# A hybrid decoder layer on eight cores: norm roots on GpSimd, RG-LRU functions in pairs, six SwiGLU banks, a down projection that ends by token tile

## The chip, the cores and the metric

The kernel runs on all 8 cores of one Trainium2 chip. Each core computes one sequence of the batch of 8 with all weights, and no core talks to another. The metric is the device time of the slowest core in microseconds (us); lower is better.

## The reference, cut to what matters

One layer on x of 8 x 2048 x 1024 (f32). `rms_norm(x, g)` is x / sqrt(mean(x²) + 1e-6) · g, row by row.

```
h = rms_norm(x, g_mix);  z = h @ w_in + b_in             # 1024 -> 512 + 1024 + 1024 + 1024
y_a = s5_mixer(u_a)        # 32 groups: input product, diagonal complex recurrence over time,
                           # output product, gelu, z * sigmoid(z @ w_glu + b)
y_b = rglru_mixer(u_b)     # causal conv of width 4 -> xc; r, i = sigmoid of block products of xc;
                           # log_a = -8 r softplus(-lambda); a = exp(log_a)
                           # bx = sqrt(1 - exp(2 log_a)) * i * xc;  h_t = a h_(t-1) + bx
merged = sigmoid(gate_a) * (y_a @ w_a) + sigmoid(gate_b) * (y_b @ w_b)
x = x + merged @ w_o
h2 = rms_norm(x, g_ffn)
x = x + (silu(h2 @ w_gate) * (h2 @ w_up)) @ w_down       # 1024 -> 2816 -> 1024 (SwiGLU)
gate_p = sigmoid(rms_norm(x, g_ple_gate) @ w_ple_gate + b)
e = rms_norm(p @ w_ple, g_ple)                            # p: 256 wide, an input
x = x + gate_p * e;  out = rms_norm(x, g_final)
```

## The kernel before, in words

Each core walks its 2048 rows as NB = 4 blocks of TB = 512 columns (channels lie on the partitions); where a row norm is taken, a block is four token tiles of 128 rows. `order()` (lines 40 to 170) writes one list of steps for the whole run, by hand, as tuples (kind, block, i, j). Each engine's program goes through this list and issues what it has to do for a step, so the list is the order of work on every queue; semaphores tie the queues together. There is no planner with costs.

Per block b the list holds these stages:

- **Merge**, eight steps `mg`: gate products ga and gb (8 matmuls each), pa (4) and pb (8). ScalarE evicts the gates with Tanh, VectorE multiplies and adds (lines 1175 to 1182).
- **w_o**, four steps `wo`, one a token tile: 16 matmuls into two PSUM banks, added to the residual `x_res` by VectorE (line 1188). Behind it the norm of each tile: `ns` (ScalarE squares with a row sum, line 872, then Sqrt, line 874; VectorE reciprocal, line 1194, and scaling to `xnf`, line 1201) and `nt` (TensorE turns the tile, 8 transposes, line 618; ScalarE evicts it).
- **SwiGLU**, 22 steps `ffm` of 16 matmuls (gate 8, up 8), and one step later `ffe`: Silu on ScalarE into one of four `ftmp` buffers, product with the up bank on VectorE into `hid` (line 1205).
- **Down projection**, steps `dnm`: two column halves, and in each six slabs of up to four rows of `hid`; each slab goes through all four token tiles, so all four accumulations end with the sixth slab (line 734). `dne` adds them to `x_res` (line 1210).
- **PLE** (per-layer embedding): the norm of each token tile as above (`ns`, `nt`), `pe` (the product of p, 4 matmuls, line 747; two squares, line 893, and Sqrt, line 895), `pa` (scaling, line 1230), `pg` (gate product, 18 matmuls, lines 756 and 757; Tanh), `px` (lines 1237 and 1241), `pf` (final norm: square, line 911, Sqrt, line 913, reciprocal, line 1248, scaling, line 1250, and the store).

Beside these (`beside()`) the list holds the recurrences of block b + 1 and the input norm of block b + 2: `xl` (load x), `xs` (square, Sqrt, scaling), `xt` (turn), `ua` and `ub` (products with w_in), S5 steps `sx..` and `sy..` with `bi` and `bo` (a DMA round trip through DRAM that regroups rows), `glm` and `gle` (w_glu), and RG-LRU steps for eight channel tiles: `lc` (conv on VectorE), `ri` (two matmuls; two Tanh; two Exp, lines 836 and 837), `ld` (VectorE; Sqrt on ScalarE, line 841), `le` (VectorE product, scan, line 1100, and a copy to `A3` on GpSimd, line 578). In blocks 0 to 2 one channel tile passes about every three `ffm` steps. ScalarE holds one set of functions at a time; a change of set shows as ACT_TABLE_LOAD.

Weights come as f32 from DRAM in slabs, cast to bf16 into a ring of NSLOT = 9 slots (`slab_table`, and `issue` at line 514, on the GpSimd queue). A slot is filled again at the step that last uses it: GpSimd's in-order queue waits there for TensorE. PSUM has eight banks (`bank_table`): 0 and 1 for S5, 2 and 3 in turn for the other scan products, 4 to 7 in turn for the rest, so two pairs of SwiGLU banks.

```python
                elif kind == "ffe":                       # ScalarE, line 878
                    if i >= 4:
                        e.wait_ge(*drain_of(("fu", b, i - 4)))
                    evict(("fg", b, i), F(i % 4), bank_of(("fg", b, i)), AF.Silu)
```

## Time and profile before

| | |
|---|---|
| time, median of 3 runs | 1536.05 us (1535.62, 1536.05, 1538.97) |
| span of the profiled execution, slowest core (core 7) | 1537.6 us |
| spans of the eight cores | 1518.8 to 1537.6 us |
| mean granted TensorE clock, core 7 | 0.852 |
| busy: TensorE, VectorE, ScalarE, GpSimd | 1097.2, 711.1, 657.1, 224.0 us |
| chain that ended last | PE 45%, DVE 14%, ACT 13%, issue 12%, DMA 10% |
| moved by DMA | 174.4 MB; weight queue 53.2% and the other 9.5% of 16 engines' span |

The own time of the profiled execution is its span and what lies around it. It is not listed apart from the runs; the longest run shown, 1538.97 us, is 1.4 us above the span, the median 1.5 us below it. Engines: PE is TensorE, DVE VectorE, ACT ScalarE, POOL GpSimd, SP the queue for other DMAs. PEclk is the granted TensorE clock, with 1.0 as 2.4 GHz and 0.5 as 1.2 GHz.

### The profile page before, as it was taken

Reading aid. Unit: us, or ns where it says so; the run is one execution under the profiler, and the core shown is the slowest. Engines: PE = TensorE matmul, PEld = TensorE weight load, DVE = VectorE, ACT = ScalarE, POOL = GpSimd, SP = SyncE. Lnnn points to the kernel's source line nnn. Section 1 sums busy time; section 2 is a strip of 40 time slices with the busy share of each in tenths; the row PEclk is TensorE's granted clock in tenths of the full one; section 3 lists DMA queues with packets and bytes.
Section 4 is the critical chain, followed back from the end, with each engine's and each line's share of the span. In section 5 each row is a group of like instructions: output and inputs, shape, how many; then the busy total and the mean of one; then the engine's idle time right before and its main releaser. Section 6 shows DMA issues by size and latency. Waiting matters only on the chain.

```text
span 1537.6 us, 17632 instructions; the slowest of 8 cores (1518.8 to 1537.6 us)
## 1 busy us (share of the span) xinstructions
PE 1097.2 (71%) x5440; PEld 486.3 (32%) x5440; DVE 711.1 (46%) x1154; ACT 657.1 (43%) x938; POOL 224.0 (15%) x337
## 2 busy tenths in 40 slices
PE   0321534876995896988487987997587959789965
PEld 0100312332442342433233432443233423344431
DVE  4485383326755235755344325664363045232125
ACT  2421542525555447226366346145365064131036
POOL 2047001110121110110111101121011101111100
PEclk9655755997897998987799998997799979999977
DMA  9400302995655794995547784977465819999831
GB/s 180 92 14 1 61 14 51 188 161 95 96 87 93 145 167 88 205 172 97 92 81 138 137 152 89 216 133 132 68 108 87 142 24 180 193 158 152 127 64 55
DMA packets 87579, 174.41 MB, mean 113 GB/s; under 512 B 41088, under 2 KB 45248, under 8 KB 87488
## 3 DMA queue, kind: packets, MB, share of 16 engines
q0 software_dynamic: 38672, 132.24, 53.2%
q1 hardware_dynamic: 48816, 41.04, 9.5%
q8 instruction: 47, 0.77, 0.2%
q14 instruction: 44, 0.36, 0.1%
HBM read 292.88 MB, written 12.58 MB: 199 GB/s over the span
## 4 chain that ended last, share of the span: by engine, by line
PE 45%; DVE 14%; ACT 13%; issue 12%; DMA 10%; POOL 3%; SPq 2%; DVEq 1%; ACTq 0%; POOLq 0%
PE ps L611 27%; PE ps L734 10%; DMA slot<-wall 4%; ACT L765 2%; PE ps L714 2%; DMA dtab<-s5d 2%; DMA w<-u_rows 2%; ACT xnf L872 1%; PE ps L685 1%; ACT L836 1%; ACT ftmp L765 1%; PE ps L756 1%; DVE hm L1100 1%; DVE lcx L1083 1%; DVE ftmp L1237 1%
## 5 line engine op out<-in xcount | busy, mean ns | idle before, releaser
L611 PE MATMUL ps<-h,slot 128*128 128x512 bf16 x1408 | 345.0, 406 | 62.4 <-ACT ftmp L765 56.2
L524 POOL DMA_DIRECT2D slot<-wall x260 | 138.2, 534 | 1023.1 <-PE ps L611 696.7
L611 PE MATMUL ps<-hm,slot 128*128 128x512 bf16 x896 | 234.4, 413 | 67.5 <-ACT hm L765 42.6
L611 PEld LDWEIGHTS ps<-h,slot 128*128 128x128 bf16 x1408 | 142.8, 103 | 260.2 <-issue 121.5
L1205 DVE TENSOR_TENSOR hid<-ftmp,ps 128x512 bf16<-128x512 f32 x88 | 60.4, 686 | 254.0 <-ACT ftmp L765 174.0
L734 PE MATMUL ps<-slot,hid 128*128 128x512 bf16 x704 | 154.1, 379 | 0.0
L611 PEld LDWEIGHTS ps<-hm,slot 128*128 128x128 bf16 x896 | 91.6, 104 | 191.9 <-issue 105.6
L765 ACT ACT_TABLE_LOAD x72 | 92.4, 1283 | 77.3 <-POOL A L578 45.5
L765 ACT ACTIVATE ftmp<-ps 128x512 f32<-128x512 f32 x120 | 69.5, 596 | 79.5 <-PE ps L611 77.5
L765 ACT ACTIVATE ftmp<-ps,hcol 128x512 f32<-128x512 f32 x64 | 43.1, 687 | 120.5 <-PE ps L611 120.4
L734 PEld LDWEIGHTS ps<-slot,hid 128*128 128x128 bf16 x704 | 68.5, 98 | 81.4 <-issue 0.5
L1180 DVE SCALAR_TENSOR_TENSOR ftmp<-ftmp,ps 128x512 f32<-128x512 f32 x64 | 43.4, 686 | 101.7 <-PE ps L611 91.7
L872 ACT ACTIVATE xnf<-x_res 128x1024 bf16<-128x1024 f32 x32 | 33.7, 1054 | 109.3 <-PE ps L734 78.1
L765 ACT ACTIVATE hm<-ps,hcol 128x512 f32<-128x512 f32 x64 | 40.6, 686 | 92.9 <-PE ps L638 86.3
L1083 DVE SCALAR_TENSOR_TENSOR lcx<-a2r,colp_sb,lcx 128x512 f32<-128x512 bf16 (+1 forms) x96 | 74.9, 780 | 10.4
L714 PE MATMUL ps<-slot,hid 128*128 128x512 bf16 x256 | 61.0, 393 | 18.1 <-DMA slot<-wall 10.3
L638 PE MATMUL ps<-lcx,wr_sb 128*128 128x512 bf16 x32 | 14.3, 448 | 82.0 <-DVE lcx L1083 82.0
L1210 DVE TENSOR_TENSOR x_res<-x_res,ps 128x512 f32<-128x512 f32 x32 | 20.9, 683 | 112.0 <-PE ps L734 112.0
L756 PE MATMUL ps<-slot,h 128*128 128x512 bf16 x256 | 72.5, 435 | 0.0
L841 ACT ACT_TABLE_LOAD x29 | 37.2, 1283 | 75.4 <-DVE hm L1092 75.3
L618 PE MATMUL ps<-ident_bf,xnf 128*128 128x128 bf16 x256 | 24.8, 257 | 57.1 <-DVE xnf L1201 57.1
L611 PE MATMUL ps<-w,w_glu_sb 128*128 128x512 bf16 x64 | 22.5, 519 | 57.0 <-DMA w<-z_rows 57.0
(168 smaller groups left out, 1420.0 us busy)
## 6 DMA issues: line engine op xcount, KB each, us to landing
slot<-wall POOLq DMA_DIRECT2D x220, 512.0 KB, 7.2
slot<-wall POOLq DMA_DIRECT2D x32, 384.0 KB, 13.9
...
```

The lines of the kernel that those rows point to most:

```text
L524: e.dma_start(out=slots[n % NSLOT][:, 0:size], in_=src[:, 0:size]).then_inc(dslab[n % NSLOT], 16)
L611: mm = e.matmul(bank, lhsT=w[:, c0 + k * step:c0 + k * step + 128], rhs=rhs(k), start=(k == 0), stop=(k == kt - 1))
L618: mm = e.transpose(out=bank[:, k * 128:(k + 1) * 128], in_=src[:, k * 128:(k + 1) * 128], identity=ident_bf[:])
L714: mm = e.matmul(bank, lhsT=blk(hid, k)[:, i * 128:(i + 1) * 128], rhs=w[:, (k % 4) * 512:(k % 4 + 1) * 512], start=(k == 0), stop=(k == 7))
L734: mm = e.matmul(bank, lhsT=blk(hid, k)[:, tt * 128:(tt + 1) * 128], rhs=w[:, (k % 4) * 512:(k % 4 + 1) * 512], start=(k == 0), stop=(k == 21))
L756: e.matmul(bank, lhsT=blk(h2, k)[:, i * 128:(i + 1) * 128], rhs=w[:, (k % 4) * 512:(k % 4 + 1) * 512], start=(k == 0), stop=False)
L765: e.activation(out=out, in_=in_, func=func, **kw).then_inc(drained[at[group][0]], 1)
L841: e.activation(out=lru_buf(b, 3), in_=lru_buf(b, 3), func=AF.Sqrt, bias=one_col, scale=1.0).then_inc(lru_a, 1)
L872: e.activation(out=xnf[:, (j % 2) * D:(j % 2 + 1) * D], in_=xr_tile(j), func=AF.Square, accum_out=stat[:, w:w + 1]).then_inc(ns_a, 1)
L1083: e.scalar_tensor_tensor(out=acc if k < 3 else xcb[i % 2], in0=ub[:, k:k + TB], scalar=col(C_CONVW + 8 * k + i), in1=acc, op0=ALU.mult, op ...
L1180: e.scalar_tensor_tensor(out=t, in0=t, scalar=1.0, in1=bank_of((name, b, i)), op0=ALU.add, op1=ALU.mult).then_inc(drained[at[(name, b, i)] ...
L1205: e.tensor_tensor(out=blk(hid, i), in0=F(i % 4), in1=bank_of(("fu", b, i)), op=ALU.mult).then_inc(drained[at[("fu", b, i)][0]], 1)
```

## The change

One diff changes these parts:

1. **Norm roots.** The four kinds of norm (`xq`, `nq`, `pq`, `fq`) leave only the square with row sum on ScalarE. GpSimd makes the reciprocal root of the 128 x 1 column in two instructions (multiply and add, then power -0.5). The Sqrt on ScalarE and the reciprocal on VectorE go, and so do the memsets of `stat`.
2. **RG-LRU in pairs.** For two channel tiles ScalarE runs Exp, Exp, Relu, Relu, Exp, Exp, Sqrt, Sqrt in one step `lg`. VectorE's min/multiply (line 1092) becomes the Relu. Buffers of the second tile lie in `ftmp`, so SwiGLU has two Silu buffers in place of four, and the gates of the merge move to `hid`.
3. **PSUM banks.** SwiGLU pairs go in turn through banks 2 to 7 (three pairs), scan products through 0 and 1 meanwhile. `wo`, `pe` and `pg` take two neighbouring banks, evicted by one instruction of 1024 columns. The Tanh of `pg` stays in PSUM.
4. **First SwiGLU columns by token halves.** `ffh` computes columns 0 to 2 for token tiles 0 and 1 (48 matmuls of 256 columns), then, after the transposes of tiles 2 and 3, the other half.
5. **Down projection.** In each half three slabs go through all token tiles as before; the last three (rows 12 to 21) go tile by tile (`dnt`, 10 matmuls each), so tile 0 ends 30 matmuls before tile 3.
6. **Order.** The list is rewritten: RG-LRU of block b + 1 starts in the merge stage (`lc` 0 at M5, `ri` 0 at M7, `lg` 0 after the first `wo`); `glm` and `gle` lie in the down projection for all blocks; the last final norm of a block lies in the next block's first merge step; `x_res` loads at merge step 3 for blocks 1 to 3. A slab is issued two steps later in GpSimd's program. Merge slabs are packed anew (14 of 512 KB in place of 8 of 512 KB and 8 of 384 KB).

```diff
+            def root(ready, c):                                    # GpSimd
+                e.wait_ge(*ready)
+                e.tensor_scalar(out=rcol[:, c:c + 1], in0=stat[:, c:c + 1], scalar1=1.0 / D, scalar2=EPS, op0=ALU.mult, op1=ALU.add).then_inc(root_p, 1)
+                e.wait_ge(root_p, 2 * roots[steps[n]] + 1)
+                e.tensor_tensor(out=rcol[:, c:c + 1], in0=rcol[:, c:c + 1], in1=half_col, op=ALU.pow).then_inc(root_p, 1)
...
-                    e.activation(out=rcol[:, w:w + 1], in_=stat[:, w:w + 1], func=AF.Sqrt, bias=eps_col, scale=1.0 / D).then_inc(ns_a, 1)
-                    e.reciprocal(out=r, in_=r).then_inc(ns_v, 1)
...
+                elif kind == "lg":                                 # ScalarE
+                    for m in tiles:
+                        e.wait_ge(*drain_of(("r", b, m)))
+                        e.activation(out=lru_buf(b, m, 2), in_=lru_buf(b, m, 0), func=AF.Exp, bias=dcol[:, 8 + m:9 + m], scale=dcol[:, 8 + m:9 + m]).then_inc(lru_a, 1)
+                    for k, m in enumerate(tiles):
+                        e.wait_ge(lru_a, v0 + 1 + k)
+                        e.activation(out=lru_buf(b, m, 2), in_=lru_buf(b, m, 2), func=AF.Relu, bias=one_col, scale=-1.0).then_inc(lru_a, 1)
+                    for m in tiles:
+                        e.activation(out=lru_buf(b, m, 0), in_=lru_buf(b, m, 0), func=AF.Exp, bias=dcol[:, m:m + 1], scale=dcol[:, m:m + 1]).then_inc(lru_a, 1)
+                    for k, m in enumerate(tiles):
+                        e.wait_ge(lru_a, v0 + 3 + k)
+                        e.activation(out=lru_buf(b, m, 2), in_=lru_buf(b, m, 2), func=AF.Sqrt).then_inc(lru_a, 1)
...
-                    if i >= 4:
-                        e.wait_ge(*drain_of(("fu", b, i - 4)))
-                    evict(("fg", b, i), F(i % 4), bank_of(("fg", b, i)), AF.Silu)
+                    if i >= 2:
+                        e.wait_ge(*drain_of(("fu", b, i - 2)))
+                    evict(("fg", b, i), F(i % 2), bank_of(("fg", b, i)), AF.Silu)
...
+            if kind in ("fg", "fu"):                               # bank_table
+                return 2 + (2 * g[2]) % 6 + (kind == "fu"), 1
...
+                elif kind == "dnt":                                # TensorE
+                    for k in range(12, 22):
+                        mm = e.matmul(bank, lhsT=blk(hid, k)[:, j * 128:(j + 1) * 128], rhs=w[:, (k % 4) * 512:(k % 4 + 1) * 512], start=False, stop=(k == 21))
...
-        issue_at.setdefault(dn_steps[end - 1] if isinstance(end, int) else step_of[end], []).append(n)
+        issue_at.setdefault((dn_steps[end - 1] if isinstance(end, int) else step_of[end]) + 2, []).append(n)
...
+            plan(n, (... ("M5", (("ub", 0), ("ub", 1), ("lc", 0))), ("M6", (("lc", 1),)), ("M7", (("ub", 2), ("ub", 3), ("ri", 0))),
+                     ("W0", (("ri", 1), ("lg", 0))), ("W1", (("lt", 0), ("lt", 1))), ("W3", (("le", 0),)), ...
+                     ("F5", (("ri", 2), ("ub", 4))), ("F6", (("ri", 3), ("lt", 2), ("lt", 3), ...)), ("F7", (("lg", 1), ("ub", 5), ("lc", 4), ...)),
+                     ("F8", (("lc", 5), ...)), ("F9", (... ("le", 1), ...)), ...   # lg 2 at F12, lg 3 at F17
+        for kind, i in (("pa", 0), ("nt", 0), ("nt", 1), ("ns", 2), ("pg", 0), ("ns", 3), ("nt", 2), ("pe", 1), ("pq", 1), ("px", 0), ("pg", 1), ("gm", 0), ("pa", 1), ("fq", 0), ("nt", 3),
+                        ("pf", 0), ("pe", 2), ("pq", 2), ("px", 1), ("pg", 2), ("pa", 2), ("fq", 1), ("pf", 1), ("pe", 3), ("pq", 3), ("px", 2), ("pg", 3), ("pa", 3), ("fq", 2), ("pf", 2), ("px", 3)):
```

M0 to M7, W0 to W3, F3 to F21, D0 to D12 and P0 to P3 name the places beside the merge, w_o, SwiGLU, down and PLE steps.

## Rows read from the trace of the kernel before

**Rows 1.** Busy time by stretch: start:end, length, busy of each engine, clock, DMA.

```profile
core 7: us, PE busy (x) PEld busy (x) DVE busy (x) ACT busy (x) POOL busy (x), PEclk, DMA share, GB/s
0.00:384.00 384.00, 165.13 (x1096) 77.48 (x1097) 200.49 (x323) 145.28 (x196) 78.58 (x77) 0.73 0.45 86
384.00:523.00 139.00, 112.97 (x506) 49.10 (x505) 77.61 (x132) 77.10 (x95) 20.69 (x34) 0.86 0.59 98
562.00:721.00 159.00, 129.12 (x674) 57.97 (x671) 94.90 (x162) 76.34 (x123) 19.15 (x34) 0.88 0.80 148
721.00:860.00 139.00, 102.29 (x413) 42.21 (x414) 58.19 (x95) 74.67 (x92) 18.51 (x32) 0.87 0.55 94
860.00:898.00 38.00, 38.00 (x201) 18.08 (x200) 8.80 (x14) 9.82 (x16) 5.80 (x11) 1.00 1.01 169
898.00:1052.60 154.60, 128.03 (x679) 57.46 (x676) 94.80 (x161) 76.92 (x124) 19.61 (x35) 0.89 0.79 152
1228.00:1360.60 132.60, 98.49 (x446) 42.55 (x444) 57.67 (x85) 60.42 (x99) 14.47 (x28) 0.89 0.72 135
1360.60:1438.40 77.80, 77.80 (x352) 34.89 (x353) 14.45 (x21) 14.44 (x23) 11.08 (x21) 0.98 0.95 152
1475.40:1537.60 62.20, 31.73 (x126) 12.55 (x124) 30.34 (x44) 37.33 (x65) 0.00 (x0) 0.73 0.09 35
```

**Rows 2.** Timeline of ScalarE in block 1's SwiGLU, one channel tile's table loads.

```profile
824.63 1.28 ACT L836 ACT_TABLE_LOAD   x1
825.93 0.81 ACT L836 ACTIVATE hm<-hm,dcol 128x512 f32<-128x512 f32 x1
827.47 1.28 ACT L765 ACT_TABLE_LOAD   x1
831.24 1.28 ACT L841 ACT_TABLE_LOAD   x1 [1.88 <-DVE hm L1092]
833.27 1.28 ACT L765 ACT_TABLE_LOAD   x1
```

**Rows 3.** Timeline of TensorE in the same stretch.

```profile
829.50 3.61 PE L611 MATMUL ps<-h,slot 128*128 128x512 bf16 x16 [2.59 <-ACT ftmp L765]
835.31 5.30 PE L611 MATMUL ps<-h,slot 128*128 128x512 bf16 x16 [2.19 <-ACT ftmp L765]
```

**Rows 4.** Groups of instructions by shape: busy us, mean ns of one, idle before.

```profile
L1100 DVE TENSOR_TENSOR_SCAN hm<-hm,carry_lru 128x512 f32<-128x512 f32 x32 | 43.0, 1343 | 3.4
L872 ACT ACTIVATE xnf<-x_res 128x1024 bf16<-128x1024 f32 x32 | 33.7, 1054 | 109.3 <-PE ps L734 78.1 <-DVE x_res L1210 17.1 <-DVE x_res L1188 14.1
L841 ACT ACTIVATE hm<-hm,cst 128x512 f32<-128x512 f32 x32 | 23.2, 724 | 5.9 <-DVE hm L1092 5.5
L1237 DVE SCALAR_TENSOR_TENSOR ftmp<-ftmp 128x1024 f32<-128x1024 f32 x16 | 19.6, 1225 | 2.5 <-issue 1.1 <-DVE ftmp L1230 0.7
L874 ACT ACTIVATE rcol<-stat,cst 128x1 f32<-128x1 f32 x32 | 9.5, 297 | 2.2
L567 POOL TENSOR_SCALAR s_out<-h 128x1024 bf16<-128x1024 f32 x2 | 6.0, 3000 | 0.3 <-POOL h L564 0.3
L571 POOL MEMSET m8T<- 128x16 f32 x1 | 0.1, 125 | 0.1
```

**Rows 5.** Timelines of VectorE, TensorE around the first `wo`, and TensorE in PLE.

```profile
130.88 3.18 DVE L1100 TENSOR_TENSOR_SCAN hm<-hm,carry_lru 128x512 f32<-128x512 f32 x1
...
336.74 2.75 PE L714 MATMUL ps<-slot,hid 128*128 128x512 bf16 x12 [1.95 <-DVE hid L1182]
347.54 1.87 PE L714 MATMUL ps<-slot,hid 128*128 128x512 bf16 x4 [8.06 <-DMA slot<-wall]
...
940.85 1.67 PE L747 MATMUL ps<-slot 128*128 128x512 bf16 x4 [3.07 <-DVE ftmp L1230]
```

**Rows 6.** DMA of block 1's PLE to block 2's merge: busy tenths in 40 slices.

```profile
DMA  9999299230000040999999999999999999999799
```

**Rows 7.** DMA queue of the slabs, whole run: packets, MB, share of 16 engines.

```profile
q0 software_dynamic: 38672, 132.24, 53.2%
```

More of the change, by code:

```diff
@@ L170, in order @@
+        if n == NB:
+            add("fq", b, 3)
+            add("pf", b, 3)
     return out
@@ L1224, in dve @@
                         e.wait_ge(*drain_of(("fu", b, 21)))
[L1225 to L1230 removed]
+                    if k > 0:
+                        e.wait_ge(px_v, k)
```

717 lines of the change are left out of this document (362 added, 355 removed), and 24 rows, old and new, of tables (at, out, s).

## The prediction, on record before the result

> **What bounds the kernel now.** Read the table of stretches first [rows 1]. In the down projection TensorE is busy for all 38 us of 860 to 898 at clock 1.00: 176 matmuls at 0.216 us, which is TensorE's pace here. Block 3's SwiGLU has nothing beside it and takes 77.8 us. The same 22 columns in blocks 0 to 2, with the recurrences of the next block beside them, take 139 us each, with TensorE busy for 102 to 113 and VectorE for 58 to 78 (block 2 repeats block 1). What fills the rest is seen on ScalarE [rows 2]: one channel tile has four table loads of 1.28 us (to Exp, to Silu, to Sqrt, to Silu), and behind Exp and Sqrt the Silu of a SwiGLU column waits. TensorE, two bank pairs ahead, stands 2.59 and 2.19 us for it [rows 3], and the 16 matmuls behind the second gap take 5.30 us instead of 3.61: after a stretch of gaps the granted clock has dropped (mean 0.87 in this stretch), so a gap costs twice. The second loss lies between down projection and the next SwiGLU: 159, 154.6 and 132.6 us, and 62.2 us at the end of block 3 [rows 1]. There each token tile's norm runs through ScalarE, VectorE, TensorE and back, and in PLE the next tile's product waits some 3 us [rows 5]. The third is DMA. While PLE holds its slots nothing moves (the zeros in [rows 6]), then the engines are full to the end of the merge. Slabs take 53.2% of 1537.6 us in all [rows 7], or 818/252 = 3.25 us per 512 KB.
>
> **SwiGLU of blocks 0 to 2.** Per pair of tiles eight loads become three. The run `lg` is 3 x 1.28 + 4 Exp x 0.81 + 2 Relu and 2 Sqrt x 0.72 = 10.0 us in one piece [rows 2, 4]; Relu is not in the trace, between 0.4 (VectorE's part it replaces) and 0.8 (Exp), taken as Sqrt's 0.72. Behind it wait the Silu of the next column, the `ub` eviction and then VectorE's product. Cover: when `lg` starts, TensorE still has half a column and three free pairs, 1.7 + 3 x 3.46 = 12.1 us, where two pairs gave 8.6. So the run is just hidden; with the next Silu and product (0.6 + 0.7) and the hops it is even, and I charge 2 us for each of three runs. TensorE's own work is 77.8 (the columns), 44 other matmuls (9.5: `ub` 4 to 7, `ri` 2 to 7) and one S5 half, at most 7, by what is left of 102.3 busy: 94. Add 6 for the runs and 3 for the transposes of tiles 2 and 3 between the halves of columns 0 to 2: 103 instead of 139, so -36 in block 1 and -36 in block 2. Block 0 has both S5 halves here: 101 + 9 = 110, -29. VectorE has about 85 us of work in it, so this term is the least sure; the bounds are 105 and 125. Two Silu buffers instead of four cost nothing while VectorE follows within a column (0.7 of 3.46 us). Matmuls of 256 columns are not in the trace; at the pace of 512 columns each half costs 0.11 us, at the worst 0.216, and then 96 of them add 10 us a block. I take 0.11, nearest to the 0.10 us of one weight load. In block 3 only the 3 us are new: +3.
>
> **Down projection.** The count of matmuls is the same. `glm` moves in, 16 x 0.216 = 3.5 us; its DMA round trip has from D0 to D4, 11 us. +4 in blocks 0 to 2, 0 in block 3.
>
> **PLE.** Tile 0 ends 30 x 0.216 = 6.5 us before tile 3. Its chain is addition 0.7, square with sum 1.25, root, scaling 1.3 [rows 4], so tiles 0 and 1 are ready when TensorE is, and one transposition and eviction (2 us) are open. Then TensorE's work sets it: 4 x 18 matmuls (15.5), `pe` 2.6, transposes 2.5, `ua` 7 in blocks 0 and 1: 29 us with the first 2, 24 without `ua`. VectorE has four times 5 us beside it. Between two tiles: Tanh 1.1, `px` 2 x 1.23, `pa` 1.3, while TensorE has 3.9 of product and more. The last final norm of a block goes under the next merge.
>
> **Roots.** On the path Sqrt 0.30 and reciprocal 0.16 with their hops, and up to two loads, become two GpSimd instructions with a hop between. Neither the multiply-add nor the power of one column is in the trace. The floor is a memset's 0.13 us, the ceiling 3.0 us, a GpSimd tensor-scalar over 1024 columns [rows 4]; I take 0.5 for each, 1.0 a root, since one column lies near the floor. At the ceiling a root costs 6 us.
>
> **Merge and w_o.** The merge of blocks 1 and 2 has TensorE work of 48.4 (224 matmuls), `ub` 7, S5 7, `ri`: 63. DMA from the time `pe` 3 frees its slots (5 us before PLE ends): 13 slabs and 4 for w_o at 3.25, and some 4 MB at the other queue's rate (9.5% of 1537.6 for 41 MB, 3.6 us per MB) = 70 us. So both give 65 and the 20 us won in PLE stay won, barely. In w_o `lg` 0 (10 us) stands ahead of the four squares: 3.5 + 1.3 + 10 until the first square, then 1.25 + 1 + 1.3 + 0.6 + 1 and the second tile, 22 us from the first w_o matmul to the first half column. Behind `lg` 0 wait the norms, and TensorE for them, about 8 us. From the end of the down projection to SwiGLU: 29 + 65 + 2 (products into `hid`) + 22 = 118, instead of 159 and 154.6: -41 and -36. Block 3: 24, then DMA-bound (11 + 4 slabs 49, other 14, so 59 after PLE), then 18 without recurrences: 101 instead of 132.6, -31. The rows show the same wait of w_o on its slabs, 8.06 us in block 0 [rows 5], and I leave it in.
>
> **Ends.** Stretch 0 to 384: the fill has two RG-LRU pairs and both S5 halves after the constants, some 6 us less; the merge is TensorE's and the input's as before, with 3 us of `ub` more; from the first w_o matmul at 336.7 to SwiGLU took 46 us and takes 22 plus the 8 of the slab, -16. Sum -18. After the last down projection: 24 us of PLE less 2, Tanh 1.1, `px` 2.5, square 1.3, root 1, scaling 1.3, store 3: 32 to 34 instead of 62.2, -28.
>
> **Sum.** -18 - 29 - 36 - 36 - 41 - 36 - 31 + 3 + 12 - 28 = -240. From the span of 1537.6 that is 1297.6; the median of the runs lies 1.5 below the span, so 1296.
>
> **Two rules of the Trainium skill.** ScalarE's instruction after a load starts 1.30 us after the load did, 824.63 to 825.93 [rows 2]. The Trainium skill, ScalarE: Activation LUTs, What ACT_TABLE_LOAD costs, adds to the 1283 ns a drain of some 1380 ns to every change of set; by it `lg` would be an estimated 14 us, longer than its cover, and each of 12 runs would leave 2 to 4 us more. The trace disagrees for this kernel, so the sum goes without it. A scan on VectorE took 3.18 us beside GpSimd's setup work, where the mean is 1.34 [rows 4, 5]. SBUF — State Buffer, Two separate sides, in the Trainium skill says that a GpSimd instruction and a VectorE instruction with two SBUF inputs lock each other out for the whole instruction; by it a root could wait a scan's 1.3 us twice. The trace agrees that they meet. With 2.6 us more on four or five roots a block, the sum would be some 40 us higher, 1336; that lies in the range.
>
> **The rivals.**
> *Stalls stay (30%).* VectorE and ScalarE in order fall behind at `lg`, `le` and the conv, TensorE stands 5 to 8 us at each run, and the clock falls behind each as in [rows 3]. For it: the even cover, block 0's VectorE load. Against: ScalarE loses 20 loads, 26 us, a block. Twelve runs x 5 = 60, and 10 to 20 of slow clock: 1335 to 1400, say 1365.
> *DMA becomes the bound (8%).* Three slots are held to the end of each tail and issues come two steps later. 818 + 146 us of transfer and four PLE holes of 25 us give 1064 as the floor, so it decides only where it meets the merge. If the whole of PLE's gain is given back in the merge (20 x 3) and SwiGLU starts short of slabs (5 x 3): 1370.
> *Slower: the power on GpSimd is slow (6%).* Place: 12 roots in each PLE and 4 in each w_o stage, in one in-order queue, with the slab issues queued behind them. If a root takes P, PLE and w_o grow to 16 P a block in place of 29 + 22; the saving of 240 is gone at 16 P = 51 + 60, P = 7 us. At P = 9, 4 x 16 x 2 more: 1665. For it: the operation is nowhere in the trace and the engine needs 3.0 us for the plain one over 1024 columns. Against: one column.
> *It does not do what it says (2%).* Loads are placed automatically; if Relu or the Tanh between forced its own set, `lg` would keep six to eight loads, and SwiGLU its 139: 1400.
> *Better (8%).* Every run hidden and clock at 1.0 in w_o as well: 1235 to 1250.
>
> **How the numbers follow.** The forecast has 46% with a range of its own of 1255 to 1335. The range 1238 to 1400 leaves out the slow power, the rare ends of the stalls and a part of the better case. What a measurement can tell from no change is about 0.2%, 3 us. Slower by more: 7% (the power, and a rest for a mechanism I do not see); within: 1%; faster: 92%.
>
> **What would show it.** Table loads: 12 a block beside a few in the fill, where the recurrences alone had 32 a block. SwiGLU of blocks 1 and 2 at 100 to 106 us, clock over 0.95; gaps of TensorE behind `ffm` 9, 14 and 19 would show the cover short. PLE at 24 to 29 us with TensorE's gaps under 2 us; a root of two GpSimd instructions under 1.2 us. In w_o a gap of about 8 us behind `lg` 0. Merges at 62 to 68 us with DMA full; 75 would be the DMA rival. I am wrong if SwiGLU stays above 120 us, if GpSimd's power takes over 2 us, or if what PLE gains comes back as DMA waits.

## The result, and the profile after

The changed kernel takes 1470.2 us (median of 4, 1465.1 to 1475.3) where the kernel before takes 1536.1 (median of 3); the ratio is 0.9554, 95% interval 0.9523 to 0.9585. It is faster by some 67 us (66 by the medians, 68 by the ratio), where 240 were forecast, and it lies above the forecast range (1238 to 1400). The chip has a second, slower state, and executions that fell into it are left out of every time given here. The profiled execution has a span of 1467.5 us. First the busy time by stretch, laid at the same places as [rows 1] (start:end, length, busy time of each engine with its instructions, clock, DMA share, GB/s): SwiGLU 0, the end of the down projection to SwiGLU 1 in four pieces (down, PLE, merge, w_o), SwiGLU 1, block 3's SwiGLU and the tail.

```profile
core 1: us, PE busy (x) PEld busy (x) DVE busy (x) ACT busy (x) POOL busy (x), PEclk, DMA share, GB/s
356.60:492.00 135.40, 110.03 (x620) 54.94 (x621) 77.71 (x143) 55.30 (x79) 26.32 (x39) 0.86 0.66 109
492.00:547.00 55.00, 47.53 (x230) 21.31 (x227) 16.00 (x19) 16.36 (x26) 11.34 (x24) 0.94 0.76 149
547.00:588.50 41.50, 32.39 (x149) 13.26 (x148) 18.35 (x16) 17.01 (x26) 10.28 (x21) 0.88 0.43 74
588.50:677.00 88.50, 69.35 (x338) 30.29 (x338) 45.20 (x72) 19.49 (x30) 14.84 (x27) 0.85 0.90 178
677.00:704.40 27.40, 18.02 (x83) 8.26 (x83) 9.78 (x10) 16.12 (x24) 3.96 (x9) 0.88 0.45 85
704.40:816.50 112.10, 97.10 (x541) 48.99 (x542) 61.82 (x111) 52.55 (x74) 24.12 (x37) 0.94 0.71 123
1302.70:1383.50 80.80, 79.02 (x417) 40.96 (x418) 15.66 (x22) 15.09 (x24) 13.06 (x25) 0.98 0.98 160
1422.30:1467.50 45.20, 25.00 (x117) 9.84 (x113) 23.03 (x19) 17.41 (x26) 9.50 (x18) 0.81 0.12 48
```

SwiGLU 1 fell from 139 us to 112.1, the tail from 62.2 to 45.2; but the merge of block 1 takes 88.5 us with the DMA engines 0.90 full, where 65 were forecast. Down, PLE and merge together have grown. From the last down product to the last PLE gate product the kernel before takes 46.2, 47.9 and 46.6 us (blocks 0 to 2) and the changed one 40.8, 38.3 and 31.2; from there to the first w_o product 71.3, 70.4 and 59.0 became 89.2, 84.8 and 69.6. PLE gained 5, 10 and 15 us and the merge lost 18, 14 and 11. The whole in one table, in us, with the forecast's own terms beside it. "Down to w_o" runs from the first down matmul of a block to the first w_o matmul of the next:

| | to first w_o | w_o 0, 1, 2, 3 | SwiGLU 0, 1, 2, 3 | down to w_o, 0, 1, 2 | down 3 to end | sum |
|---|---|---|---|---|---|---|
| before | 337 | 47, 40, 34, 26 | 139, 139, 138, 78 | 157, 158, 144 | 99 | 1537 |
| forecast | 335 | 31, 22, 22, 18 | 110, 103, 103, 81 | 138, 138, 125 | 71 | 1297 |
| after | 328 | 28, 27, 27, 20 | 135, 112, 112, 81 | 185, 178, 149 | 84 | 1467 |

Next what TensorE waited for in the changed kernel (engine, tile and line that wait <- what ended the wait: us in total, times, longest). Five rows are shown; waits for the conv and its Tanh (61.2, 48.1 and 39.9 us) lie mostly in the start of the run, before the first w_o, as in the kernel before.

```profile
PE ps L761 <- DVE s_bf L1226: 55.2, 6, 15.0
PE ps L690 <- DMA slot<-wall: 47.0, 9, 13.5
PE ps L690 <- DMA w<-z_rows: 29.4, 4, 14.0
PE ps L803 <- ACT h L857: 20.5, 8, 3.4
PE ps L717 <- DVE stmp L1190: 7.6, 1, 7.6
```

The same view of the kernel before:

```profile
PE ps L611 <- ACT ftmp L765: 63.3, 29, 6.0
PE ps L618 <- DVE xnf L1201: 57.1, 19, 6.0
PE ps L611 <- DMA w<-z_rows: 57.0, 4, 15.7
PE ps L714 <- DMA slot<-wall: 10.3, 3, 8.1
```

The wait that the change aimed at, for the Silu (ftmp), is gone: 63.3 us became 0.2. Two others took its place. The S5 products (L761) wait 55.2 us for their state `s_bf` (27.0 of it in the start, the rest in the SwiGLUs), where the same products of the kernel before waited 16.1 us under another name (stmp). And TensorE waits for slabs 51 us in all instead of 18. Over all releasers its idle time fell from 427 to 381 us only, its busy time from 1097 to 1072.

How the first new wait comes about is read from timelines of the changed kernel around `lg` 3, the last run in block 0's SwiGLU (start, us, engine, line, operation). ScalarE:

```profile
460.68 1.28 ACT L927 ACT_TABLE_LOAD   x1
461.98 0.81 ACT L927 ACTIVATE hm<-hm,dcol 128x512 f32<-128x512 f32 x1
463.40 0.71 ACT L930 ACTIVATE hm<-hm,cst 128x512 f32<-128x512 f32 x1
466.15 1.28 ACT L935 ACT_TABLE_LOAD   x1
468.61 1.28 ACT L857 ACT_TABLE_LOAD   x1
469.90 1.08 ACT L857 ACTIVATE ftmp<-ps 128x512 f32<-128x512 f32 x2
```

VectorE in the same time:

```profile
463.88 0.68 DVE L1220 TENSOR_TENSOR stmp<-stmp,cosT 128x512 f32<-128x512 f32 x1
470.67 0.69 DVE L1271 TENSOR_TENSOR hid<-ftmp,ps 128x512 bf16<-128x512 f32 x1 [6.11 <-ACT ftmp L857]
471.28 0.20 DVE L1223 COPY s_bf<-s_bf 128x16 bf16<-128x16 bf16 x1
472.19 0.69 DVE L1226 TENSOR_TENSOR s_bf<-stmp 128x512 bf16<-128x512 f32 x1
```

And TensorE, here and at the first gate of the merge of block 1:

```profile
473.23 0.21 PE L761 MATMUL ps<-w,s_near 128*128 128x64 bf16 x1 [7.29 <-DVE s_bf L1226]
...
602.70 1.86 PE L690 MATMUL ps<-w,slot 128*128 128x512 bf16 x4 [12.09 <-DMA slot<-wall]
606.38 1.86 PE L690 MATMUL ps<-hm,slot 128*128 128x512 bf16 x4 [1.81 <-DMA slot<-wall]
```

The paired run holds ScalarE from 460.68 to the Silu at 469.90, 9.2 us (forecast 10.0). TensorE's columns are covered by their six banks. But VectorE is in order: its next step is the column's product (L1271), which needs that Silu, and behind it stand three short S5 steps (L1223 to L1226) that need nothing of ScalarE. They end at 472.9 instead of about 466, and TensorE, which has the S5 products next in its order, stands 7.29 us. The cover was reckoned for one consumer of the run; the loss came through a second queue behind it.

The 7.61 us wait in the same SwiGLU has the same root. It stands before `ri` 6 (VectorE's row, then TensorE's):

```profile
451.57 0.68 DVE L1190 TENSOR_TENSOR stmp<-ps,sinT 128x512 f32<-128x512 f32 x1
452.39 0.59 PE L717 MATMUL ps<-lcx,wr_sb 128*128 128x512 bf16 x1 [7.61 <-DVE stmp L1190]
```

In the SwiGLU the scan products now have banks 0 and 1 alone, which S5 uses too. So `ri` 6 waits until VectorE has read the second S5 half out of its bank (L1190), and VectorE comes to that only after the product that had waited 5.76 us for `lg` 2, a conv and two scans.

### The profile page after: what moved, and what is told of

It is laid out like the page before. It is cut to its first block, busy times and chain, and to the rows that moved or that the text cites. A ratio compares the mean times of both kernels' runs of the same rounds, so it can differ in the third digit from the quotient of the medians.

```text
span 1467.5 us, 17633 instructions; the slowest of 8 cores (1436.9 to 1467.5 us)
## 1 busy us (share of the span) xinstructions
PE 1072.0 (73%) x5632; PEld 499.9 (34%) x5632; DVE 675.4 (46%) x983; ACT 500.3 (34%) x732; POOL 305.1 (21%) x489
## 4 chain that ended last, share of the span: by engine, by line
PE 47%; DVE 14%; DMA 13%; issue 12%; ACT 10%; POOL 2%; SPq 1%; DVEq 0%; ACTq 0%; POOLq 0%
PE ps L690 26%; DMA slot<-wall 6%; PE ps L848 4%; PE ps L803 3%; PE ps L791 3%; PE ps L828 3%; PE ps L818 2%; DVE lcx L1151 2%; DMA dtab<-s5d 2%; PE ps L764 2%; DMA z_rows<-w 2%; DMA stmp<-x 1%; PE ps L761 1%; DVE x_res L1013 1%; ACT L935 1%
## 5 line engine op out<-in xcount | busy, mean ns | idle before, releaser
L690 PE MATMUL ps<-h,slot 128*128 128x512 bf16 x1216 | 279.0, 390 | 0.2 <-ACT ftmp L857 0.2
L690 PEld LDWEIGHTS ps<-h,slot 128*128 128x128 bf16 x1216 | 120.9, 100 | 149.9 <-issue 15.6
L1271 DVE TENSOR_TENSOR hid<-ftmp,ps 128x512 bf16<-128x512 f32 x88 | 59.9, 684 | 194.7 <-ACT ftmp L857 102.0
L1251 DVE SCALAR_TENSOR_TENSOR hid<-hid,ps 128x512 f32<-128x512 f32 x64 | 43.3, 684 | 140.0 <-PE ps L690 138.5
L857 ACT ACTIVATE hid<-ps,hcol 128x512 f32<-128x512 f32 x64 | 43.8, 686 | 169.5 <-PE ps L690 169.5
L717 PE MATMUL ps<-lcx,wr_sb 128*128 128x512 bf16 x32 | 13.7, 429 | 116.2 <-DVE lcx L1151 61.2
L599 POOL TENSOR_SCALAR rcol<-stat 128x1 f32<-128x1 f32 x80 | 22.9, 286 | 342.4 <-ACT xnf L967 125.0
L857 ACT ACTIVATE ftmp<-ps 128x512 f32<-128x512 f32 x88 | 51.1, 595 | 113.6 <-PE ps L690 105.0
L818 PE MATMUL ps<-slot,hid 128*128 128x512 bf16 x384 | 84.5, 379 | 0.0
L1151 DVE SCALAR_TENSOR_TENSOR lcx<-a2r,colp_sb,lcx 128x512 f32<-128x512 bf16 (+1 forms) x96 | 77.6, 808 | 10.3
L828 PE MATMUL ps<-slot,hid 128*128 128x512 bf16 x320 | 75.0, 389 | 0.0
L690 PE MATMUL ps<-A,slot 128*128 128x512 bf16 x256 | 64.2, 396 | 13.9 <-DMA slot<-wall 13.9
L791 PE MATMUL ps<-slot,hid 128*128 128x512 bf16 x256 | 67.6, 428 | 6.5 <-DMA slot<-wall 4.3
L761 PE MATMUL ps<-w,s_near 128*128 128x64 bf16 x128 | 29.1, 228 | 55.2 <-DVE s_bf L1226 55.2
L803 PE MATMUL ps<-h,slot 128*128 128x256 bf16 x384 | 46.5, 285 | 20.5 <-ACT h L857 20.5
```

The costliest lines, as they stand in the source:

```text
L690: mm = e.matmul(bank, lhsT=w[:, c0 + k * step:c0 + k * step + 128], rhs=rhs(k), start=(k == 0), stop=(k == kt - 1))
L761: e.matmul(dst, lhsT=s5_near[:, grp * 128:(grp + 1) * 128], rhs=U[:, grp * NCH:(grp + 1) * NCH], start=True, stop=False)
L791: mm = e.matmul(bank[:, hf * 512:(hf + 1) * 512], lhsT=blk(hid, k)[:, i * 128:(i + 1) * 128], rhs=w[:, (k % 4) * 512:(k % 4 + 1) * 512], s ...
L803: mm = e.matmul(bank[:, i * 256:(i + 1) * 256], lhsT=w[:, q * 1024 + k * 128:q * 1024 + (k + 1) * 128], rhs=blk(h2, k)[:, i * 256:(i + 1) ...
L818: mm = e.matmul(bank, lhsT=blk(hid, k)[:, tt * 128:(tt + 1) * 128], rhs=w[:, (k % 4) * 512:(k % 4 + 1) * 512], start=(k == 0), stop=False)
L828: mm = e.matmul(bank, lhsT=blk(hid, k)[:, j * 128:(j + 1) * 128], rhs=w[:, (k % 4) * 512:(k % 4 + 1) * 512], start=False, stop=(k == 21))
```

## The experiments

All edits are to the changed kernel unless it says otherwise. Ratios are to the kernel before, timed on the same chip, with 95% intervals.

**A quarter of the weight bytes, after and before.** In both kernels:

```diff
+                full = size
+                if size <= held.get(n % NSLOT, 0):
+                    size = size // 4
+                held[n % NSLOT] = max(full, held.get(n % NSLOT, 0))
                 e.dma_start(out=slots[n % NSLOT][:, 0:size], in_=src[:, 0:size]).then_inc(dslab[n % NSLOT], 16)
```

> The changed kernel, but each weight slab that goes into a buffer that has already held as large a one carries a quarter of its columns (the output is not the reference's): about the same instructions, a quarter of the weight bytes. Theory 'transfers' (what the gate stage won is handed back in the merge, where the DMA share is 0.90 to 0.94 and TensorE waits up to 12.09 us for a slab): the merges of blocks 1, 2, 3 fall from 88.5, 83.9, 69.3 us to some 65, 65, 56, so 1400 us, ratio to before 0.91. Rival 'VectorE order' (the missing gain sits in the SwiGLU and the down projection, where the S5 input waits behind the RG-LRU run of 10 us): the merges keep most of their length, 1450 us or more, ratio 0.94 to 0.955.

> The kernel before with the same cut of the weight slabs to a quarter (the output is not the reference's). Its TensorE waits for slabs are 57 us (w<-z_rows, partly the RG-LRU transfers) and little else. Theory 'transfers': the kernel before gains less by light slabs than the changed one, 20 to 40 us (1500 to 1515, ratio 0.975 to 0.985), since its SwiGLU waits for ScalarE hide the transfers; the change is then worth 100 us or more with light slabs against 67 with full ones. Rival: both gain the same, and the change is worth 67 us with or without.

After: 1383.1 us, ratio 0.8994 (0.8977 to 0.9011). Before: 1507.5, 0.9804 (0.9782 to 0.9825). With full slabs the change is worth 67 us, with light ones 124. So transfers cost the changed kernel 87 us and the kernel before 30. The stretch from the first down matmul to the next w_o falls from 185, 178, 149 to 155, 157, 125 us; the SwiGLUs stay at 135, 112, 112. In the kernel before the same stretches stay where they were (159.6, 158.2 against 157.4, 158.4), though its DMA engines are just as full in the merge (busy share 1.01 and 183 GB/s from 605 to 680.6 us). Its stretch moves 25.0 MB in 157 us, the changed one 27.0 MB; in the forecast's 138 us that would be 196 GB/s throughout, an estimate above the rate that full engines moved there. That TensorE's waits for norms gave the transfers their time in the kernel before is the likely reading; it was not tested by itself. From the first `pe` product of block 1 to w_o, and from the last down product to w_o, in the light kernel:

```profile
815.30:932.00 116.70, 103.91 (x520) 45.53 (x519) 64.35 (x88) 40.10 (x61) 29.05 (x52) 0.93 0.41 85
821.00:932.00 111.00, 98.21 (x488) 42.66 (x486) 61.45 (x85) 36.58 (x55) 26.03 (x47) 0.92 0.41 84
```

With full slabs the first of the two takes 130.3 us with TensorE busy for 106.1. And a wait still costs more than itself, as in [rows 3]: the eight products behind it take 3.57 us instead of 1.89 (light kernel, the same merge):

```profile
867.17 3.57 PE L696 MATMUL ps<-A,slot 128*128 128x512 bf16 x8 [3.98 <-DMA slot<-wall]
...
874.18 1.89 PE L696 MATMUL ps<-hm,slot 128*128 128x512 bf16 x8
```

So even with light slabs PLE and merge take 111 us with TensorE busy for 98; they were forecast at 96 in all.

**Which slabs, and how many bytes.** The cut above with the condition that the slab is one of the merge's (`ga`, `pa`, `gb`, `pb`), with the opposite condition, and for all slabs with `// 2` for `// 4`:

> The changed kernel with a quarter of the columns in the merge's slabs only (14 of some 63 a block; the output is not the reference's). Theory 'the bytes of the merge meet the merge' (DMA share 0.90 to 0.94 there, 0.43 in PLE): nearly all of the 87 us that light slabs gave comes back, 1390 to 1405, ratio 0.905 to 0.915. Rival 'the slabs are late all along' (DN, w_o, first SwiGLU columns): under half of it, 1430 or more, ratio 0.93 and up.

> The reverse: every slab but the merge's has a quarter of its columns (the output is not the reference's). By 'the bytes of the merge' it gives back little, the down projections' 7 us and a part of w_o's: 1435 to 1455, ratio 0.933 to 0.947. By 'late all along' it gives most: under 1420.

> All slabs with half of their columns (the output is not the reference's). If the cost of the full ones is the bytes over a bound (needs of 178 to 182 GB/s in the merge against some 180 moved), half of the bytes lies well under it and gives nearly the whole 87 us: 1385 to 1395, ratio 0.90 to 0.907. If it grows with every byte (contention with the other loads and with the engines), half of it: 1420 to 1430, ratio 0.925 to 0.93.

Merge's alone: 1421.7 us, 0.9228 (0.9190 to 0.9267), 49 us less. All but the merge's: 1431.3, 0.9297 (0.9252 to 0.9342), 39 us less. Neither theory had it: 22% of the slabs (14 of some 63 a block) carry just over half of the cost, the rest lies with slabs loaded around them, and 49 + 39 = 88 is the whole. Half the bytes everywhere gives 71 of the 87 us (1399.0, 0.9078, 0.9038 to 0.9119): nearer to a bound that is passed than to a price for each byte. DMA queues of the merge of block 1 in the changed kernel (588.5 to 677; packets, MB, share of 16 engines):

```profile
q0 software_dynamic: 2716, 9.88, 67.9%
q1 hardware_dynamic: 4432, 5.83, 21.7%
slot<-wall POOLq DMA_DIRECT2D x21, 512.0 KB, 12.9
```

The forecast had 17 slabs and 4 MB after `pe` 3, 70 us. In this stretch alone 21 issues go out, 9.9 MB (18.8 slabs) land on this queue and 5.8 MB on the other. By the shares above they hold all 16 engines for 60 and 19 us, 79 of the 88.5.

**Is the issue late, the ring short, or the other queue in the way?** Issue at the step that frees the buffer:

```diff
-        issue_at.setdefault((dn_steps[end - 1] if isinstance(end, int) else step_of[end]) + 2, []).append(n)
+        issue_at.setdefault((dn_steps[end - 1] if isinstance(end, int) else step_of[end]) + 0, []).append(n)
```

> The changed kernel with GpSimd issuing each weight slab at the step that frees its buffer, instead of two steps later. In the changed kernel three slabs whose buffers are free by the end of the down projection (547 us) go out together at 556.59, behind the roots of the PLE norms, and the DMA share of the PLE stretch is 0.43. Theory 'late issue' (the transfers are short in the merge because the queue stood idle in PLE): DN to merge of blocks 0, 1, 2 fall by 8 to 15 us each, 1440 us, ratio 0.935. Rival 'bandwidth' (the bytes of the merge alone take its time, 178 GB/s): 0.950 to 0.957. Third: the roots now wait behind the slab issues' own waits and the norms come later, ratio above 0.957.

1479.9 us, 0.9604 (0.9549 to 0.9659): no gain. But GpSimd's timeline of the edited kernel (its core 1) shows that the edit hardly reached the slabs it was meant for:

```profile
555.47 0.19 POOL L599 TENSOR_SCALAR rcol<-stat 128x1 f32<-128x1 f32 x1 [6.25 <-ACT xnf L967]
555.80 0.55 POOL L601 TENSOR_TENSOR rcol<-rcol,cst 128x1 f32<-128x1 f32 x1
556.59 1.67 POOL L585 DMA_DIRECT2D slot<-wall  x3 [0.24 <-issue]
```

The three slabs leave 6.1 us after this core's last down product (550.50), where they left 9.5 us after it, since their new place is still behind the root of the third tile, which waits 6.25 us for its square. The edit also cost something elsewhere: block 0's SwiGLU takes 142 us instead of 135 on every core, with two new waits of TensorE, 3.00 and 2.72 us, before `ri` 4 and behind it. So these three alone were moved in a later pair of runs, on the changed kernel and on the faster version below:

```diff
+        off = -3 if not isinstance(end, int) and end[0] == "dn" and end[2] == 1 else 2
-        issue_at.setdefault((dn_steps[end - 1] if isinstance(end, int) else step_of[end]) + 2, []).append(n)
+        issue_at.setdefault((dn_steps[end - 1] if isinstance(end, int) else step_of[end]) + off, []).append(n)
```

> The changed kernel with only the three slabs that reuse the down projection's last buffers (DN, second half) moved in GpSimd's order, from behind the roots of PLE's third and fourth tile to ahead of them. They then leave when TensorE's last down matmul ends, near 547 us, and not at 556.59. The earlier issue test left them at 556.59, since its new place was still behind the third tile's root. Theory 'late issue': the merges' first slab waits (12.09 us in block 1) fall by some 9 us, 1440 to 1450, ratio 0.936 to 0.943. Theory 'bytes': the same waits return later in the merge, 1463 to 1472, ratio 0.951 to 0.957. If the roots of the third tile wait behind the issues and decide: above 1475.

> The same move on top of the three moves that gave 1442.9 (0.9385). Late issue: 1415 to 1425, ratio 0.920 to 0.927. Bytes: 1436 to 1444, ratio 0.934 to 0.940.

1469.2 us, 0.9562 (0.9509 to 0.9615), and 1451.7 us, 0.9432 (0.9381 to 0.9484). Now the three leave at 545.85, 0.5 us after the last down product, and TensorE in the merge of block 1 waits:

```profile
595.99 1.86 PE L691 MATMUL ps<-w,slot 128*128 128x512 bf16 x4 [7.79 <-DMA slot<-wall]
599.41 3.57 PE L691 MATMUL ps<-hm,slot 128*128 128x512 bf16 x8 [1.56 <-DMA slot<-wall]
635.13 3.46 PE L691 MATMUL ps<-hm,slot 128*128 128x512 bf16 x8 [4.84 <-DMA slot<-wall]
```

The first wait fell by 4.3 us, the one at the merge's end grew from 3.38 to 4.84, and the slowest core gained nothing: 1469.2 against 1470.2, and 1451.7 against the faster version's 1442.4. The mean span of the eight cores, over all runs, fell from 1457.5 to 1453.0 us in the first pair and not at all in the second (1430.4 and 1431.3). So late issue is worth a few us at most, not the 20 to 30 of its theory; the bytes stand.

```diff
-NSLOT = 9
+NSLOT = 8
```

> The changed kernel with eight slab buffers instead of nine. Theory 'look-ahead' (in PLE six of nine buffers are held, so only three slabs of the merge can be under way while the transfers run at 0.43 of their time; the merge then starts short): one buffer fewer leaves two for the merge, each merge and each down projection grows by a slab's time or more, 4 to 8 us in seven places: 1500 to 1520, ratio 0.975 to 0.99. Rival 'bytes' (the merge is bound by what it has to move, whenever it starts): 1470 to 1485, 0.955 to 0.965.

1480.0 us, 0.9633 (0.9608 to 0.9658), about 10 us slower and near the edge of what bytes alone allow. One buffer less of look-ahead costs that much; one more was not tried.

```diff
-                        e.dma_start(out=xr_tile(tt), in_=x_d[t0 + tt * 128:t0 + (tt + 1) * 128, :]).then_inc(dxr[tt], 16)
+                        xw = D if b == 0 else D // 4
+                        e.dma_start(out=xr_tile(tt)[:, 0:xw], in_=x_d[t0 + tt * 128:t0 + (tt + 1) * 128, 0:xw]).then_inc(dxr[tt], 16)
```

> The changed kernel with the residual's input (x_res, four loads of 512 KB in the merge) cut to a quarter of its columns in blocks 1 to 3 (the output is not the reference's): 1.57 MB fewer of the 15.8 MB that the merge stretch of block 1 moves at 178 GB/s. Theory 'bytes in the merge': 1.57/0.178 = 9 us off the merges of blocks 1 to 3, 1440 to 1450, ratio 0.937 to 0.945. Rival 'the slab queue alone is late' (the other queue's transfers run beside it at no cost): 1465 to 1470, 0.952 to 0.957.

1459.1 us, 0.9516 (0.9450 to 0.9582). The interval touches both theories; the trace has the stretches at 178, 178, 144 us against 185, 178, 149, but within one execution of the changed kernel the first stretch alone runs from 174.5 to 185.0 us over the eight cores. Their mean span fell from 1457.5 to 1445.0 us, about half of the 27 us of the first theory. Undecided.

**VectorE's order.**

```diff
-("F7", (("lg", 1), ("ub", 5), ("lc", 4), ("sxc", 0))), ("F8", (("lc", 5), ("sxd", 0))),
+("F7", (("lg", 1), ("ub", 5), ("lc", 4), ("sxc", 0), ("sxd", 0))), ("F8", (("lc", 5),)),
...
-("F16", (("ri", 7), ("lt", 6), ("lt", 7))), ("F17", (("lg", 3), ("sxc", 1))), ("F18", (("sxd", 1), ("sym", 1))),
+("F16", (("ri", 7), ("lt", 6), ("lt", 7), ("sxc", 1), ("sxd", 1))), ("F17", (("lg", 3),)), ("F18", (("sym", 1),)),
```

> The changed kernel with the last S5 input steps (sxc, sxd) taken ahead of the RG-LRU run of their slot (F7, F16) instead of in it and behind it. TensorE's wait for the S5 state (s_bf, L1226: 55.2 us in 6 waits, mean 15.0 for the largest form) is then over before its product comes. Theory 'VectorE order': the waits go from 55 us to under 15, the SwiGLUs of blocks 0, 1, 2 fall by 10, 5, 5 us, 1450 us, ratio 0.942. Rival 'transfers': what the SwiGLU wins is waited for slabs behind it, ratio 0.950 to 0.956.

1450.2 us, 0.9424 (0.9392 to 0.9457): 20 us. The SwiGLUs are 129, 105, 105 us instead of 135, 112, 112, nothing else moves by more than the spread between cores, and the wait has become (same view as above):

```profile
PE ps L761 <- DVE s_bf L1226: 32.5, 5, 15.0
```

The reading is confirmed in size: the waits in the SwiGLUs fell from 28.2 to 5.4 us. The wait as a whole did not go under the expected 15, since 27.0 us of it, two waits of 12.0 and 15.0, lie in the start, before the first SwiGLU, where nothing was moved. Together with issue at the step itself:

> Both: slabs issued at the step that frees their buffer, and the last S5 input steps ahead of the RG-LRU run (which alone gave 1450.2, 0.942). If late issue is a cause of its own the two add: 1420 to 1435, ratio 0.92 to 0.932. If only bandwidth counts: 0.938 to 0.944, as without.

1448.9, 0.9404 (0.9358 to 0.9449): as without it.

**SyncE's order.** In the table of D0 `("bo", 1)` is taken out and put behind block b+2's `xl` 0 and 1:

```diff
+        if n < NB:
+            at.setdefault("D0", []).append(("bo", n, 1, 0))
```

> The changed kernel with the load of the block after next's input (xl 0, 1) ahead of the round trip of the S5 output (bo 1) in SyncE's order at D0, where it stands behind it. Theory 'SyncE order' (the input norm and then the gain of the PLE gate come late in the down projection, so that its first tile's norm is waited for): the down projections of blocks 0 and 1 fall from 54.9 and 54.7 us by 3 to 6 us each, 1462 us, ratio 0.950. Rival: the transfers set the pace there (DMA share 0.76, 0.78), nothing moves, ratio 0.953 to 0.958; if the round trip becomes late instead, the merge of the next block waits for it and the ratio is above 0.958.

1475.8 us, 0.9596 (0.9554 to 0.9638). The theory falls: the down projections did not get shorter (from first down matmul to `pe` 50.9 and 51.8 us instead of 47.5 and 47.7), because the GLU's read of z_rows is what TensorE waits for there, and it now comes later (9.1 and 10.9 us of wait instead of 5.5 and 6.0).

**What carries the SwiGLU's gain: banks, pairing or fewer loads?**

```diff
-                return 2 + (2 * g[2]) % 6 + (kind == "fu"), 1
+                return (2 + (2 * g[2]) % 6 if g[2] < 3 else 4 + (2 * g[2]) % 4) + (kind == "fu"), 1
```

> The changed kernel with the SwiGLU's column pairs from the fourth on in four PSUM banks (4 to 7) instead of six; the RG-LRU run for two tiles stays. The SwiGLU's wait for its banks (ftmp, 0.2 us with six) comes back: a pair of banks comes free two columns, 12.1 us less 6.05, after it was filled, against a run of 9.2 us plus a Silu and its product. Theory 'the banks carry the SwiGLU gain': 12 runs x 4 to 6 us = 48 to 72 us more, 1520 to 1540, ratio 0.99 to 1.00. Rival 'the paired run alone carries it': 0.955 to 0.965.

1478.5 us, 0.9597 (0.9545 to 0.9648). TensorE's wait for the Silu comes back to a third:

```profile
PE ps L690 <- ACT ftmp L857: 20.2, 6, 3.7
```

The six banks carry some 8 us, with intervals that overlap (the changed kernel's ends at 0.9585). Then the two tiles one after the other inside the run, six banks kept:

```diff
-                    for m in tiles:
+                    for k, m in enumerate(tiles):
                         e.wait_ge(*drain_of(("r", b, m)))
+                        if k == 1:
+                            e.wait_ge(lru_a, v0 + 4)
                         e.activation(..., func=AF.Exp, ...).then_inc(lru_a, 1)
-                    for k, m in enumerate(tiles):
-                        e.wait_ge(lru_a, v0 + 1 + k)
+                        e.wait_ge(lru_a, v0 + 4 * k + 1)
                         e.activation(..., func=AF.Relu, ...).then_inc(lru_a, 1)
-                    for m in tiles:
                         e.activation(..., func=AF.Exp, ...).then_inc(lru_a, 1)
-                    for k, m in enumerate(tiles):
-                        e.wait_ge(lru_a, v0 + 3 + k)
+                        e.wait_ge(lru_a, v0 + 4 * k + 2)
                         e.activation(..., func=AF.Sqrt).then_inc(lru_a, 1)
...
-                        e.wait_ge(lru_a, v0 + 7 + k)                # VectorE
+                        e.wait_ge(lru_a, v0 + 4 + 4 * k)
```

> The changed kernel, six banks, roots on GpSimd and all, but the RG-LRU functions run tile by tile inside the same slot: Exp, Relu, Exp, Sqrt and again, so six table loads a pair where the changed kernel has three (with the load back for the Silu behind). The run becomes 9.2 + 2 or 3 loads of 1.28 = 12 to 13 us in one piece. With six banks the cover is 12.1 us. Theory 'the paired run carries the gain' (four banks cost only 8 us): SwiGLU waits on ftmp come back by 3 to 4 us a run, FFNs of 120 to 124 us, 1500 to 1515, ratio 0.975 to 0.985. Rival 'six banks hide a run of either length': 1470 to 1480, 0.954 to 0.962.

1514.7 us, 0.9866 (0.9835 to 0.9896): 44 us slower. The SwiGLUs take 146, 125, 123 us. The run is 3.3 us longer (12.5 instead of 9.2), and twelve runs of that are 40 us, so nearly the whole of its length reaches the time, though TensorE's wait for the Silu is only 10.3 us in all. This shows what a longer run costs in this order. It does not put the old arrangement back, in which Silus ran between one tile's Exp and its Sqrt, so how much of the 67 us the pairing itself brought is not measured.

```diff
+                    e.wait_ge(nq_a, 8 * b + 4 * i + j + 1)
+                    e.activation(out=rcol[:, 4 + 4 * i + j:4 + 4 * i + j + 1], in_=stat[:, 4 + 4 * i + j:4 + 4 * i + j + 1], func=AF.Sqrt, bias=eps_col, scale=1.0 / D).then_inc(root_p, 1)
...
-                    e.wait_ge(*root_of("nq", b, i, j))
+                    recip(root_of("nq", b, i, j), w)
```

(and so for the other three kinds of norm; GpSimd's two column instructions go).

> The changed kernel with the norm roots as before: Sqrt on ScalarE behind each Square, the reciprocal on VectorE, no GpSimd columns; all else of the change stays. GpSimd's queue then holds slab issues alone, with no wait for a norm between them. Theory 'roots free ScalarE' (64 roots of which each pair costs ScalarE two table loads of 1.28 us beside its 0.2 us): the PLE stretches and the tail grow by some 10 us each, 1500 to 1515, ratio 0.975 to 0.985. Rival 'the roots on GpSimd hold the slabs up, and this takes the gain back': 1465 to 1480, 0.953 to 0.962.

1471.7 us, 0.9560 (0.9508 to 0.9613): the same as the changed kernel. Its table loads in groups, four of the twelve (line, engine, operation xcount | busy us, mean ns | idle before):

```profile
L841 ACT ACT_TABLE_LOAD x29 | 37.2, 1283 | 63.6 <-POOL A L642 53.0 <-PE ps L674 5.2 <-PE ps L787 5.0
L921 ACT ACT_TABLE_LOAD x16 | 20.5, 1283 | 0.3
L977 ACT ACT_TABLE_LOAD x16 | 20.5, 1283 | 32.0 <-PE ps L833 31.9
L985 ACT ACT_TABLE_LOAD x15 | 19.2, 1283 | 1.1
```

It has 107 loads where the changed kernel has 47 and the kernel before 157, so 77 us more of ScalarE time than the changed kernel, and is no slower. But that is a sum of two effects, and the rival named beforehand, that the roots on GpSimd hold the slabs up, has its part in it. The w_o stages are 2.5 us shorter, SwiGLUs 1 and 2 are 2 us longer and the tail 5 us. GpSimd issues the three slabs of the down projection's end at 544.29, 0.5 us after the last down product and not 9.5, and over the eight cores the merges are 3.5 to 4.7 us shorter on average, TensorE's slab waits 31 us instead of 47. So the loads beside the norms have a cost, in the tail above all, and slabs that leave earlier paid for it; what either is worth alone this run cannot tell.

**A faster version.** The S5 move, `ri` 4 of block 0 at F11, and `xr` of blocks 1 to 3 at M5:

> The changed kernel with three moves in the written order: the last S5 input steps ahead of the RG-LRU run (alone 1450.2 and 0.942), ri 4 of block 0 one slot later (F11), ahead of which TensorE stands 7.6 us for VectorE's conv, and the x_res load of blocks 1 to 3 at M5 instead of M3, behind more of the merge's slabs. If each is worth what its wait shows: 1432 to 1442, ratio 0.931 to 0.938. If the x_res load comes late for the first w_o tile's addition: 1450 to 1460.

1442.4 us, 0.9385 (0.9359 to 0.9411), faster than both kernels, 28 us under the changed one. SwiGLU 0 is 122 us. The 7.6 us wait, for which `ri` 4 was moved, is still there: the expectation took it for `ri` 4 behind VectorE's conv, but it stands before `ri` 6, for the bank that the second S5 half holds (see above). What went are the waits of 2.3 and 2.7 us that the S5 move had brought in around `ri` 4. The move of `xr` shows no gain (134, 134, 108 from `pe` to w_o instead of 137, 134, 108). Last, this with light slabs:

> The three moves of the last try (1442.9, against 1470.2 unmoved) together with weight slabs of a quarter of the columns (alone 1383.1; the output is not the reference's). If the two causes found so far, transfers and VectorE's order, are independent, they add: 1383 - 27 = 1356, ratio 0.882. What is then left to the forecast of 1296 is TensorE's and the engines' own work, mis-sized. If light slabs only hide what the order costs, 1370 or more.

1355.3 us, 0.8789 (0.8734 to 0.8845), where the sum of the two gives 1355: the causes add.

## Why the prediction was wrong, point by point

The experiments as stretches of the slowest core, in the table's form:

| | to first w_o | w_o 0, 1, 2, 3 | SwiGLU 0, 1, 2, 3 | down to w_o, 0, 1, 2 | down 3 to end |
|---|---|---|---|---|---|
| forecast | 335 | 31, 22, 22, 18 | 110, 103, 103, 81 | 138, 138, 125 | 71 |
| light slabs | 321 | 25, 27, 28, 20 | 135, 112, 112, 81 | 155, 157, 125 | 84 |
| S5 moved | 328 | 28, 27, 27, 20 | 129, 105, 105, 79 | 185, 181, 148 | 85 |
| light and moves | 320 | 25, 27, 27, 20 | 120, 106, 105, 81 | 161, 153, 125 | 84 |

Of the 170 us between forecast and measured span, 87 are transfers, 28 the order behind the paired run and in SwiGLU 0, and some 56 work and chains that were sized too small. The 87 count a little too much as error, since the forecast had some slab waits in it (8 us at block 0's w_o, and block 3's merge at 59 us where the light one takes 51). By place, in the slowest cores of the two traces, they are 41 us in the three merges, 24 in the down projections, 10 in PLE and 11 in the first merge and w_o.

- **Merge at 65 by TensorE and by DMA, "so both give 65 and the 20 us won in PLE stay won, barely": the step that failed most.** Merges took 88.5, 83.9 and 69.3 us. The DMA side was 15.8 MB and 79 us of full engines, not 70, since the bytes counted were those of 17 slabs and 4 MB, and the engines were 0.90 and not wholly full. With light slabs the merges fall by 15, 8 and 19 us. The rival "DMA becomes the bound" had this mechanism and 8%; its time, 1370, was too low because the rest was at the forecast's sizes. The kernel before has these transfers too and loses nothing by them in this stretch. And PLE did not win the 20 us in blocks 0 and 1 in the first place: it gained 5 and 10, and 15 in block 2, with 40.8, 38.3 and 31.2 us where 29, 29 and 24 were forecast.
- **The merge's and PLE's own work** was short too: with light slabs 34.2 us for block 1's PLE (29 forecast) and 76.8 for the merge behind it (65). The trace has the 256 products that were counted for merge and `ub`, but TensorE is idle for 8.6 us of the 76.8, the clock is 0.91 over them, and eight matmuls behind a wait take 3.6 us instead of 1.9.
- **SwiGLU 103 and 110.** The run (9.2 us) and the cover by six banks were right: Silu waits 0.2 us, 256-column matmuls 0.11 us (48 in 5.40). Named in a rival, but not in the sum, was VectorE standing behind the run with S5 steps that TensorE needs next: 7.25 us in each of SwiGLU 1 and 2, 6.40 and 7.29 in SwiGLU 0. With them moved, blocks 1 and 2 are at 105, two off; block 0 stays 10 to 12 above with all moves, with the 7.6 us wait for a bank that the forecast did not have: the six SwiGLU banks were taken from the scan products.
- **Stalls stay (30%)** had the right place, VectorE and ScalarE in order at `lg`, but wanted 12 stalls of 5 us and more; there are five of 6.4 to 7.6.
- **Down projection +4**: it is +15, +15, +10 (55.1, 54.9 and 48.2 us). Of that 9, 9 and 6 us are transfers, which light slabs take off; the GLU's wait for z_rows is 5.5, 6.0 and 3.9 us, so 11 us for that round trip was too few.
- **Roots 1.0 us:** 0.19 and 0.55 (medians) with a hop, 0.9, right in size; moving them to GpSimd was worth nothing in the whole. VectorE's instructions do meet them: the 55 powers with no VectorE instruction beside them take 0.55 us each, the 25 others 0.81 on average and up to 1.51, and each of the eight that take over 1 us ends 0.41 us after an instruction of VectorE with two inputs in SBUF. The trace agrees in this with the lock that the prediction cites (the Trainium skill, SBUF — State Buffer, Two separate sides), but an instruction lost 1.1 us by it at most, and most powers nothing, where the prediction reckoned with 2.6 us a root.
- **w_o 22:** 27. In it the half columns wait 3.4 and 1.7 us for the evicted transposes in every block (20.5 us in 8 waits), which I had left out.
- **Block 3's SwiGLU +3**: 80.8, right. **Table loads**: 47, right. **Start**: 18 forecast, 27 measured (384 to 356.6 us).
- **Tail -28**: -17 us. VectorE's order links the tiles: the chain has `px` 1.23 and 1.24 and `pa` 1.30 in a row (1442.48 to 1446.65) before TensorE gets its bank for the next `pe`, and for the last tile again.
- The drain of ACT_TABLE_LOAD (the Trainium skill, ScalarE: Activation LUTs, What ACT_TABLE_LOAD costs) was rightly left out: Exp starts 1.30 us after its load does, at 461.98, and the run of 9.2 us has no room for it.
